# Running each expert's second half behind the next expert's gate and up products

**Profile.** How to read it: one execution, slowest core, us unless ns; L and a number is a source line. 1 busy time by engine, 2 the same in 40 slices (tenths; PEclk the granted TensorE clock), 3 DMA queues, 4 the chain that set the end, 5 groups by cost and what they waited for, 6 DMA issues and landing times.

```text
span 1503.4 us, 18438 instructions
## 1 busy us (share of the span) xinstructions
PE 1317.6 (88%) x6928; PEld 764.1 (51%) x6928; DVE 598.1 (40%) x1314; ACT 356.8 (24%) x791; POOL 270.3 (18%) x283
## 2 busy tenths in 40 slices
PE   5899899998999798898989989999889979998773
PEld 1446646655645554444444564565465545455441
DVE  5635522357725321443143442435782532221112
ACT  1412021545502111111221111155551211111111
POOL 0201200000100253233230030000010026333222
PEclk8999999999999799999999999999999969999997
DMA  8801220555494799999971123044308479999984
GB/s 289 317 19 56 102 84 3 208 210 180 135 343 162 288 331 366 410 407 405 383 272 42 56 110 128 5 168 169 112 1 329 164 287 393 400 396 407 399 337 144
DMA packets 100804, 338.93 MB, mean 225 GB/s; under 512 B 30052, under 2 KB 34788, under 8 KB 75466
## 3 DMA queue, kind: packets, MB, share of 16 engines
q1 hardware_dynamic: 75176, 307.61, 52.6%
q0 software_dynamic: 15072, 16.85, 5.0%
q10 hardware_dynamic: 10468, 13.28, 2.5%
HBM read 326.23 MB, written 29.00 MB: 236 GB/s over the span
## 4 chain that ended last, share of the span: by engine, by line
PE 76%; DVE 12%; ACT 4%; issue 4%; DMA 2%; POOL 1%; SPq 0%; POOLq 0%; DVEq 0%; ACTq 0%
PE bank L506 70%; PE bank L784 3%; PE bank L895 2%; DVE pr_r L2150 2%; ACT pr_r L1507 2%; DVE pr_r L2153 1%; DVE ht_r L2008 1%; DMA big<-in_ada_w_dram 1%; PE bank L624 1%; DVE mix_r L2022 1%; DVE big L1741 1%; DVE small L2006 0%; DVE big L1926 0%; DVE ht_r L1992 0%; DMA mix_r<-x_rows 0%
## 5 line engine op out<-in xcount | busy, mean ns | idle before, releaser
L506 PE MATMUL bank<-big,pr_r 128*64 128x256 f32 (+2 forms) x3032 | 426.1, 399 | 44.6 <-DVE pr_r L2153 22.6
L506 PEld LDWEIGHTS bank<-big,pr_r 128*64 128x64 f32 (+1 forms) x3032 | 259.0, 152 | 181.7 <-issue 96.2
L506 PE MATMUL bank<-big,ht_r 128*128 128x512 f32 (+3 forms) x832 | 309.1, 555 | 1.9 <-ACT ht_r L1460 1.9
L506 PEld LDWEIGHTS bank<-big,ht_r 128*128 128x128 f32 (+1 forms) x832 | 143.5, 189 | 133.0 <-issue 121.5
L506 PE MATMUL bank<-big 128*128 128x256 f32 (+4 forms) x496 | 168.0, 477 | 23.3 <-DVE big L1933 6.6
L1656 POOL DMA_INDIRECT x_rows<-ht_r,slot_i x64 | 102.0, 1594 | 323.5 <-DVE ht_r L2156 304.6
L506 PEld LDWEIGHTS bank<-big 128*128 128x128 f32 (+2 forms) x496 | 91.6, 196 | 67.4 <-issue 29.8
L1507 ACT ACTIVATE pr_r<-bank 64x256 f32<-64x256 f32 x64 | 24.2, 378 | 405.0 <-PE bank L506 405.0
L2150 DVE TENSOR_TENSOR pr_r<-pr_r,bank 64x256 f32<-64x256 f32 x65 | 27.5, 422 | 220.0 <-ACT pr_r L1507 215.0
L2156 DVE SCALAR_TENSOR_TENSOR ht_r<-bank,mix_r,mod 128x512 f32<-128x512 f32 x65 | 48.8, 751 | 132.6 <-PE bank L506 132.6
L506 PE MATMUL bank<-ht_r,big 128*128 128x512 f32 x192 | 84.6, 603 | 1.5 <-ACT ht_r L1346 1.5
(11 more groups left out here) (305 smaller groups left out, 1229.7 us busy)
## 6 DMA issues: line engine op xcount, KB each, us to landing
big<-in_moe_w_gate_dram SPq DMA_DIRECT2D x59, 1024.0 KB, 17.8
big<-in_moe_w_up_dram SPq DMA_DIRECT2D x59, 1024.0 KB, 23.2
big<-in_moe_w_down_dram SPq DMA_DIRECT2D x59, 1024.0 KB, 26.4
big<-in_ada_w_dram SPq DMA_DIRECT2D x16, 3072.0 KB, 11.3
big<-in_w_in_dram SPq DMA_DIRECT2D x4, 3072.0 KB, 13.6
big<-in_w_out_dram SPq DMA_DIRECT2D x4, 2048.0 KB, 9.0
mod<-in_ada_b_dram SPq DMA_DIRECT2D x12, 512.0 KB, 10.5
x_tok<-in_moe_w_gate_dram SPq DMA_DIRECT2D x6, 1024.0 KB, 15.4
```

Source lines behind the costliest of these rows:

```text
L506: return nc.tensor.matmul(o, l, r, start=start, stop=stop)
```

**Starting point.**

| what | value |
|---|---|
| time, median of 3 runs | 1506.2 us (1505.44 to 1507.48) |
| profiled execution: time, span | 1505.7 us, 1503.4 us |
| TensorE (PE) busy | 1317.6 us, 88% of the span |
| VectorE (DVE) busy | 598.1 us, 40% |
| ScalarE (ACT) busy | 356.8 us, 24% |
| GpSimd (POOL) busy | 270.3 us, 18% |
| HBM over the span | 236 GB/s |
| scatters into `x_rows`, layer 0 and 1 together | from 516.4 us to 1473.5 us, 64 of them, and one of the extra block at 1482.4 us |

**Computes.**

```python
D_MODEL = 1024; SEQ = 512; DEPTH = 2; N_EXPERTS = 32; TOP_K = 2; D_EXPERT = 256

def hier_moe(h, ...):                    # chooses the experts, then calls
    ...
def grouped_expert_ffn(ht, expert_idx, gate, w_gate, w_up, w_down):
    ...
    xb = h_pad[slot_tok].reshape(n_blocks, MOE_BLOCK, D)      # gather the rows of an expert
    def expert_block(args):
        xe, e = args
        return (jax.nn.silu(xe @ w_gate[e]) * (xe @ w_up[e])) @ w_down[e]
    yb = lax.map(expert_block, (xb, block_expert)).reshape(P, D)
    y = jnp.zeros((T + 1, D), ht.dtype).at[slot_tok].add(yb * slot_gate[:, None].astype(yb.dtype))
    ...
x = x + g2 * hier_moe(h, ...)
```

**Modification.** On TensorE the body of one expert is split into four pieces, and the order becomes: `gate_up` of expert e, the activation transposes of e - 1, the x transposes of e + 1, the down product of e - 1. VectorE and ScalarE follow that order; on GpSimd the gather for expert e + 4 is issued ahead of the scatter of e.

```diff
-                def expert(e):
+                def start(e):
                     b, s = e % 2, EXPERT_SLOTS[l][e]
                     pe.wait_ge(xt_ready, NE * l + e + 1)
                     pe.wait_ge(slot_full[s], expert_full(e, l))
                     if e >= 2:
                         pe.wait_ge(acth_ready, NE * l + e - 1)
                     gate_up(b, s).then_inc(gu_done, 1)
...
+                def x_turn(e):
+                    pe.wait_ge(gathered[e % 4], NE // 4 * 16 * l + 16 * (e // 4 + 1))
+                    if e >= 2:
+                        pe.wait_ge(xt_ready, NE * l + e - 1)
+                    pe.sem_inc(waited, 1)
+                    x_transpose(e % 2, e % 4).then_inc(xt_done, 1)
+
+                def act_turn(e):
                     pe.wait_ge(acth_ready, NE * l + e + 1)
...
-                    act_transpose(b).then_inc(at_done, 1)
+                    act_transpose(e % 2).then_inc(at_done, 1)
+
+                def finish(e):
+                    b, s = e % 2, EXPERT_SLOTS[l][e]
                     pe.wait_ge(actT_ready, NE * l + e + 1)
...
                     down(b, s).then_inc(y_done, 1)
...
+                x_turn(0)
                 for e in range(NE):
-                    expert(e)
...
+                    start(e)
+                    if e == 0:
+                        pe.wait_ge(code_ready, l + 1)
+                        nc.tensor.transpose(bank[7][0:1, 0:P], o_code[:, 0:1], ident[:, :]).then_inc(over_turned, 1)
+                    else:
+                        act_turn(e - 1)
+                    if e + 1 < NE:
+                        x_turn(e + 1)
+                    if e:
+                        finish(e - 1)
...
+                act_turn(NE - 1)
+                finish(NE - 1)
@@ GpSimd
                 for e in range(NE):
+                    if e + 4 < NE:
+                        gather(e + 4)
                     scatter(e)
...
-                    if e + 4 < NE:
-                        gather(e + 4)
@@ VectorE
+                def product(e):
                     v.wait_ge(silu_ready, NE * l + e + 1)
                     if e >= 2:
                         v.wait_ge(at_done, NE * l + e - 1)
-                    times_up(b).then_inc(acth_ready, 1)
+                    times_up(e % 2).then_inc(acth_ready, 1)
+
+                v.wait_ge(gate_ready, l + 1)
+                product(0)
+                for e in range(NE):
+                    b = e % 2
                     v.wait_ge(at_done, NE * l + e + 1)
...
                     act_evac(b).then_inc(actT_ready, 1)
+                    if e + 1 < NE:
+                        product(e + 1)
                     v.wait_ge(y_done, NE * l + e + 1)
```

More of the change, by code:

```diff
@@ L966, in next_filter @@
                     return last
-                pe.wait_ge(gathered[0], NE // 4 * 16 * l + 16)
-                pe.sem_inc(waited, 1)
-                x_transpose(0, 0).then_inc(xt_done, 1)
+                x_turn(0)
                 for e in range(NE):
-                    expert(e)
-                    if e == READ_AT:
+                    start(e)
[8 more added lines that the diff above has]
+                        finish(e - 1)
+                    if e - 1 == READ_AT:
                         n_over = pe.value_load(tot_i[0:1, 0:1], min_val=0, max_val=EXTRA)
                         n_before = pe.value_load(tot_i[0:1, 1:2], min_val=0, max_val=EXTRA * DEPTH)
+                act_turn(NE - 1)
+                finish(NE - 1)
                 def over_block(r):
@@ L1522, in layer @@
                             A_(f_acc[rows, :], bank[4 + (e - 1) % 2][rows, :], ACT.Copy).then_inc(job_taken_a, 1)
-                        if JOBS.get(e + 1, ("none",))[0] == "square":
-                            t = JOBS[e + 1][1]
+                        if JOBS.get(e, ("none",))[0] == "square":
+                            t = JOBS[e][1]
                             if t:
-                                act.wait_ge(job_done, job_no[e] + 1)
+                                act.wait_ge(job_done, job_no[e - 1] + 1)
                             filter_squares(sq_next, t, l + 1)
@@ L2198, in over_block @@
                     y_evac(0, o_idx[:, 1:2]).then_inc(ov_yv, 1)
-                v.wait_ge(gate_ready, l + 1)
-                for e in range(NE):
-                    b = e % 2
+                def product(e):
                     v.wait_ge(silu_ready, NE * l + e + 1)
```

**Estimate beforehand.** TensorE and the weight DMA were taken to bind by turns along both mixture stages. The terms -7.5 (layer 0) + 0.8 (first x copy) + 1.8 (layer 1 tail) gave about -5 us: 1501 us, range 1493 to 1508 us.

**Outcome.** Change in run time: +0.59%.

| | before | changed |
|---|---|---|
| median of 6 runs | 1505.8 us (1505.3 to 1508.1) | 1516.1 us (1512.9 to 1518.6) |
| ratio, 95% interval | | 1.0059 (1.0046 to 1.0071) |
| profiled execution: time, span | 1505.7 us, 1503.4 us | 1515.5 us, 1513.1 us |
| mean granted TensorE clock, share of full | 0.966 | 0.954 |

The account below looks back on a forecast made before the run.

Parts of the forecast that it names:

- Two gaps: TensorE, where weights are in time: 0.26 us until the gated product and 0.38 us until its transpose's copy, per expert.
- From 680 to 715 us of layer 0 the stream bounds: DMA engines fully busy (1.02, 404 GB/s), so a shorter TensorE chain only waits longer for weights.
- a hole in the stream: Layer 0 weight stream, share 0.30 from 550 to 555 us: the load waiting for a gate and up product goes sooner, 3.5 us.
- another 4 us at its end: Layer 0 from 715 us, TensorE busy 33.09 of 35 us: about six experts give 0.64 us each.
- Layer 1 gains nothing: The last gate and up product of layer 1 waits for weights (1.03 us), so the stream sets the end.
- its tail is 1.8 us longer: End of layer 1: expert 30's down product and transpose, 0.45 + 0.38 + 1.94 us, replace a gap of 0.93 us.
- The first x copy is exposed: Layer 0: the first x copy is no longer hidden, which takes 0.8 us off the gain.
- The strongest way to a slower kernel: Down buffers released 3.7 us later open holes through the in-order load queue, about 5 us a layer, 1514 us; slower: 0.13.

**Why the prediction was wrong.**

The prediction was 1501 us, 1493 to 1508 us; the kernel took 1516.1 us (before 1505.8 us), a ratio of 1.0059 (1.0046 to 1.0071). The main cause: both expert stages end up waiting for the stream of weights, so the time that TensorE saves buys nothing, while the later down products free weight buffers later, which opens new holes in that stream, and lengthen the tails of both stages. Of the 9.7 us that the traced executions differ by, 4.7 us are the two tails, 2.8 us lie in layer 1 with its new hole of 2.6 us, and 1.7 us are one set of matmuls in layer 0 that ran at a lower clock. When down buffers are loaded later in the kernel before, with its TensorE order kept, it is slower by 0.26% (0.11 to 0.41%, 1510.4 us); when only expert 31 is put back in turn in the changed kernel, the loss falls from 0.59% to 0.32% (1512.2 us). When a down load brings 16 of 128 partitions, the new order is faster than the old by 22.3 us (1486.5 against 1508.8 us). That the lower clock in layer 0 belongs to the change is not shown, as it is read from one trace; all gate and up products together took 9.1 us more of TensorE's time at the lower clock, and how much of that the kernel's time holds stays open. The late down loads by themselves left the clock as it was (0.963 of full, 0.966 before), so their cost is not the clock.

Point by point:

- *Two gaps, together 0.64 us per expert, are filled.* Right, and a little more: where nothing else binds, an expert went from 7.16 to 6.37 us.
- *From 680 to 715 us of layer 0 the stream bounds, so nothing is won there.* Right: 399 GB/s at a DMA share of 1.01 after the change, 404 GB/s at 1.02 before. The sign that it was read from, a share near 1, is weaker than it looked: with the lighter down loads and the old order the share was 1.03 in layer 1 and TensorE waited for no weights. The Trainium skill, "Perfetto Trace Analysis", section "Roofline", gives about 435 GB/s for a core's 16 DMA engines together; the trace stays 7 to 8% below that figure at a share of 1.
- *Layer 0 gains 3.5 us from a hole in the stream.* Here the prediction failed. The hole from 550 to 555 us did close (share 0.30 to 1.05), but new ones of 3.8 us opened at 510 to 520 and 555 to 565 us, where the down load now waits behind the next expert's gate and up products. So the gain was nothing, not 3.5 us. In layer 1, where the prediction had no such loss, the same step opened a hole of 2.6 us (a share of 0.52 from 5 to 10 us behind the first SiLU, 1.03 before): the down load went out 8.0 us after the gate load of its expert instead of 3.8 us.
- *Layer 0 gains another 4 us at its end, where TensorE hardly waited before.* It failed for the same reason. A stage that doesn't wait for weights now is not one with weights in hand: the gate and up products of expert 31 began at 761.3 us in the changed kernel and at 761.6 us before. In the changed kernel TensorE waited 1.1 us ahead of them, and their slot's weights had been asked for 2.0 us (gate) and 6.5 us (down) later than before; then they took 5.36 us at a lower clock, 3.67 us at the full one. The prediction read slack on TensorE's side and never compared it with the arrival of the weights.
- *Layer 1 gains nothing and its tail is 1.8 us longer.* The tail was right, 2.1 us in the trace; but layer 0 has the same tail (2.6 us), and it was left out of the sum. And the stage itself became 2.8 us longer, about as much as the hole above.
- *The first x copy is exposed, 0.8 us.* A gap of 0.69 us ahead of the second expert is in the trace, but the time from the first SiLU to the second still fell, from 7.2 to 5.1 us, so it is no loss.
- *The strongest way to a slower kernel is the late release of the down buffers, about 5 us a layer, 1514 us.* That was the right mechanism, with a chance of 0.13. It opened the holes; but with only the down buffers loaded late, in the old order, it cost 4 us in both layers together, not 10, and the tails brought as much again. That 1514 us lies near the 1516.1 us measured is in part luck: 5 us a layer on 1506 us would give 1516 us, and the tails were no part of that figure.

What stays open is whether a queue order exists that keeps the gain. With gate and up loads issued ahead of the down load of the expert before, the kernel took 1516.8 us: layer 1's stage became 1.7 us shorter and layer 0's 3.1 us longer, where a down load then stood behind another wait as the ring shrinks from six slots to four. An order that differs by layer was not tried, nor were gate and up products that wait for their own two loads only: in all these kernels they wait for the slot's down load too.

**What to carry to other kernels.**

Before time is taken out of an engine, ask what the stage would run into next: compare the bytes that a step of the loop needs with what the transfers deliver in the shorter step (here 3.1 MB of weights in 6.37 us would be 494 GB/s, and even in the old 7.16 us 439 GB/s; the stretch from 680 to 715 us, with the DMA engines full, shows 404). Software pipelining that moves a product one step back also moves the release of its buffers one step back; if the refill of those buffers is the bottleneck, that alone can cost time (here about 4 us) while the reorder brings nothing. And the last step of a pipelined loop gets a longer tail in every stage that has one, so it is to be counted once per stage.

**What the runs showed of the hardware.**

- The matmuls behind a wait for weights may run at a lower clock, and the length of the wait alone does not tell how long. In the wait of 12.38 us at expert 12 the granted clock was 0.50 (1.2 of 2.4 GHz), and the 32 matmuls behind it took 5.51 us against 3.67 us; before, a wait of 3.26 us there was followed by 5.36 us, hardly less. The Trainium skill, "TensorE: Matmul & The Clock Gate", section "Part 1: The HAM clock gate", says that the throttled state is the default and that activity releases it; the rows agree: 0.50 while TensorE stood idle from 590 to 596 us, 1.00 again from 605 to 610 us. At expert 31 of layer 0 a wait of 1.12 us was followed by 5.36 us, at expert 31 of layer 1 one of 1.98 us by 3.67 us.
- Nearly a third less to load did not lower the DMA engines' share: with down loads of 16 partitions it stayed at 1.03 in the middle of layer 1 while the rate fell from about 400 GB/s to 340 and 354 GB/s, and TensorE waited for no weights there. Later in layer 1 the new order did wait, at a share of 1.00 and 350 GB/s. A share near 1 tells that the engines are occupied, not that the stage waits for them, nor how much faster a lighter stream will be.
- The down load of 16 partitions changed the routing of the second layer, and one extra block, with weights and rows fetched in series, cost 26.9 us: more than three experts of the pipelined loop.
